# Weight slabs loaded two at a time, and two turns placed later, in a hybrid decoder layer on eight cores

## The chip, the cores and the metric

The kernel runs on the 8 cores of one Trainium2 chip. Each core computes 64 of the 512 rows of the output, with no traffic between cores. The metric is the device time of the slowest core in microseconds; three timed runs gave a median of 514.15 us (513.73 to 514.47).

## What is computed

One decoder layer of width 2048 on a sequence of 512 positions, everything in float32. Cut to what matters:

```python
h = rms_norm(x, norm_g)
q, k, v, g_attn, xr, g_lru, m_attn, m_lru = split(h @ w_in)          # w_in: 2048 x 10240
q, k = rms_norm(q per head), rms_norm(k per head)                     # 8 heads of 128
ya = attention(q, k, v) * silu(g_attn)
xr = causal_depthwise_conv(xr, conv_w) + conv_b                       # 4 taps
yb = rg_lru(xr) * silu(g_lru)     # r, i = sigmoid(xr_head @ w + b); a = exp(-8 r softplus(-lam));
                                  # h_t = a_t h_{t-1} + sqrt(1 - a_t^2) i_t x_t
merged = sigmoid(m_attn) * (ya @ w_up_attn) + sigmoid(m_lru) * (yb @ w_up_lru)
x = x + merged @ w_out
x = x + (p @ w_ple) * sigmoid(rms_norm(x, ple_norm_g) @ w_ple_gate + b)
```

With blocks of 256 and a choice of one past block of two, the attention here is plain causal attention.

## The kernel before

**Tiling.** Every weight matrix is cut into slabs of 128 partitions x 1024 float32 (512 KB, 4 KB per partition). There are 268 slabs in one fixed order (`SLABS`), and TensorE uses them one after another. The kinds:

- *unit* slabs (32): half of the 2048 x 128 weights of one head of xr or k. These products are over all 512 positions and are computed in a high and a low part (three matmuls of 128x512 for each 128 rows of weights, L601 to L603, 24 per slab). ScalarE rounds the slab into the high part (`split_hi`, L775), VectorE subtracts for the low part (`split_lo`, L943); both go into a ring of three. A unit slab's stage slot is free once it is split.
- *group* slabs: 128 rows x 1024 columns of the other matrices, for the core's own 64 positions (four matmuls, L611). They are spread between unit slabs as a filling: gl, q, ml, ga, ma, ub, then after the attention ua, out, ple, gate. A group's slot is free when TensorE is done with it (`slab_used`).
- *rows* slabs (8, the input by rows, also split) and *v* slabs (16), the attention's values, L624 to L637.

**Loads.** SyncE issues all loads in order (`LOADS`, 276 of them: 268 slabs and 8 slabs of the transposed input), each into a slot that `assign_slots` picked at build time: the one whose last slab is oldest. Thirteen slots (`stage`) exist from the start, others open as buffers die (`AREAS`): `tok` behind the q turn, `lru` behind `yb`, `late` (8 slots) when TensorE has used the slab LAST_HALF (number 121), `merged`, `x1g`, `own`, `soft`, and after the last rows slab `probs` and `ring` (6), then `px`. Ahead of each load SyncE waits for the slot's last slab; a slot has a semaphore of its own. Behind load `v 0` (slab 159) SyncE waits for the last scores and loads the core's x and the gate bias (L514 to L517).

**Steps.** What the engines do between slabs is an ordered list of steps for each slab (`STEPS`), the same for all engines, made from estimated times: `DONE_US` adds up 5.6 us for a unit slab and 0.95 for a group slab; `CHAIN_US` sets 14 us per head for the recurrent branch; `split_times` picks for each split slab the first free place at which the slab should have landed by `landed_us(w)`, which is 1.62 us times its load's number less 5.4. `later(w, us)` is the slab that many estimated microseconds behind slab w.

For each head of the recurrent branch: VectorE takes the unit (`xr_take`, L1009) and convolves (L1018); ScalarE and GpSimd split the result (`xc_split`, L868 and L577); TensorE does six gate matmuls (`gates`, L719 to L721); ScalarE two sigmoids, exp and tanh (`decay`, L877 to L882), and later a root (L889); VectorE the scan (L1030). Each engine goes through the steps strictly in order.

**The two turns.** `gl_turn` and `q_turn` are transposes on TensorE (four matmuls each, L652) of the gl and the q group once ScalarE and VectorE have taken them out of the bank (gl: L840 and L1049; q: L850, L1056, L1057, L852, L1063). They stand 6 and 8 estimated microseconds behind the last slab of their group.

Of the kernel before, what the change touches and what calls it, by code (L numbers as in the profile page):

```python
# [9 lines left out]
F32 = mybir.dt.float32  # L10
# [57 lines left out]
def make_schedule():  # L68
# [30 lines left out]
    for g in range(TAIL, len(GROUPS)):  # L99
# [15 lines left out]
W_ROW = {w: i for i, w in enumerate(w for w in range(NW) if SLABS[w][0] != "rows")}  # L115

# [37 lines left out]
for head in range(1, HEADS):  # L154
    CHAIN_US.append(max(DONE_US[UNIT_END[head]], CHAIN_US[-1] + 14))
YB_AT = when(CHAIN_US[-1] + 12+15)
SOFT_AT = later(LAST_UNIT, 16)
AREAS = [("stage", STAGES, None, None), ("lru", 3, YB_AT, None), ("late", 8, LAST_HALF, None),
         ("merged", 1, LAST_UNIT, GROUP_END[GROUP_OF["ua", 0]]), ("x1g", 1, LAST_UNIT, GROUP_END[GROUP_OF["out", 0]]),
         ("own", 1, GROUP_END[GROUP_OF["ma", 1]], None), ("soft", 2, SOFT_AT + 2, None),  # L160
         ("probs", 4, ROWS_AT[XT_SLABS - 1], None), ("ring", 6, ROWS_AT[XT_SLABS - 1], None),
         ("px", 2, V_AT[KC - 1], None), ("tok", 1, later(GROUP_END[GROUP_OF["q", 0]], 10), None)]
# [3 lines left out]
def assign_slots():  # L166


    slot_of, before, last_in = [], [], {}
    waiting = list(AREAS)  # L170
    for i, (what, n) in enumerate(LOADS):
# [3 lines left out]
        retired = {area for area, _, _, until in AREAS if until is not None and what == "w" and n > until}  # L175
        free = [s for s in last_in if s[0] not in retired]
        taken = min(free, key=lambda s: -1 if last_in[s] is None else last_in[s])
        slot_of.append(taken)
        before.append(last_in[taken])
        last_in[taken] = i  # L180
    return slot_of, before, last_in


SLOT, BEFORE, LAST_LOAD = assign_slots()
SLOTS = sorted(set(SLOT))
LOADED = [16 * SLOT[:load + 1].count(SLOT[load]) for load in range(len(LOADS))]
# [29 lines left out]
def make_steps():  # L216
# [72 lines left out]
def layer(nc, w_slabs, x_rows, xT, x_own_in, pT_own, cols_in, bias_in, w_gates_in, valid_in, out):  # L289
    ctx = ExitStack()  # L290
    with ctx:
# [6 lines left out]
        stage = sb("stage", [P, STAGES, SLAB])  # L298
# [9 lines left out]
        with nc.sbuf_tensor("merged_stage", [P, SLAB], F32) as merged_stage:  # L308
            pass
        merged = sb("merged", [P, KC, OWN])  # L310
        with nc.sbuf_tensor("x1g_stage", [P, SLAB], F32) as x1g_stage:
            pass
# [29 lines left out]
        lru_stages = sb("lru_stages", [P, 3 * SLAB + 2])  # L342
# [24 lines left out]
        with nc.sbuf_tensor("tok", [P, 2, SEQ], F32) as tok:  # L367
            pass
        tok_stage = sb("tok_stage", [P, SLAB])
# [27 lines left out]
        def slot(load):  # L397
            area, i = SLOT[load]
            if area == "lru":
                return lru_stages[:, i * SLAB:(i + 1) * SLAB]  # L400
            if area in ("merged", "x1g", "own", "tok"):
                return {"merged": merged_stage, "x1g": x1g_stage, "own": own_stage, "tok": tok_stage}[area][:, :]
            return {"stage": stage, "late": late_stages, "probs": probs_stages, "ring": ring_stages,
                    "px": px_stages, "soft": soft_stages}[area][:, i, :]
# [43 lines left out]

        def wait_loaded(engine, w):
            i = LOAD_OF["w", w]  # L450
            engine.wait_ge(loaded[SLOT[i]], LOADED[i])
# [24 lines left out]
        def _(sy):  # L476
            sy.dma_start(cols[:, :], cols_in).then_inc(cols_loaded, 16)
            for i, (what, n) in enumerate(LOADS):
                area, number = SLOT[i]
                if BEFORE[i] is None and number == 0:  # L480
# [12 lines left out]
                    if area in ("probs", "ring"):  # L493
                        sy.wait_ge(slab_used, ROWS_AT[XT_SLABS - 1] + 1)
                    if area == "px":
# [8 lines left out]
                if what == "x":  # L504
                    src = xT[n]
                else:
                    src = x_rows[SLABS[n][1]] if SLABS[n][0] == "rows" else w_slabs[W_ROW[n]]
                sy.dma_start(slot(i), src).then_inc(loaded[SLOT[i]], 16)  # L508
# [84 lines left out]
        def _(pe):  # L593
# [62 lines left out]
            for w in range(len(STEPS)):  # L656
                if w < NW:
# [4 lines left out]
                    else:  # L662
                        wait_loaded(pe, w)
                        slab = slot(LOAD_OF["w", w])
# [104 lines left out]
        def _(sc):  # L769
            def split_hi(w):  # L770
# [4 lines left out]
                sc.copy(w_hi[:, at % SPLITS, :], slot(LOAD_OF["w", w])).then_inc(w_hi_ready, 1)  # L775

            def x_hi(i):

                n = LOAD_OF["x", i]
                sc.wait_ge(loaded[SLOT[n]], LOADED[n])  # L780
                for c in range(PAIR):
                    k = i * PAIR + c
                    sc.activation(act[:, k, 0, :], slot(n)[:, c * SEQ:(c + 1) * SEQ], ACT.Identity,
# [417 lines left out]
```

## Time and profile before

| | |
|---|---|
| timed runs, median | 514.15 us (513.73 to 514.47) |
| profiled execution | 512.75 us; span of the slowest core 511.2 us |
| spans of cores 0 to 7 | 508.1, 506.2, 505.9, 511.1, 507.5, 505.3, 509.8, 511.2 us |
| granted TensorE clock, cores 0 to 7 | 0.990, 0.994, 0.996, 0.984, 0.995, 0.993, 0.988, 0.992 |
| busy, core 7 | TensorE 92%, its weight loads 52%, VectorE 36%, ScalarE 36%, GpSimd 10% |
| DMA | 148.14 MB, mean 290 GB/s |

The profile is that of core 7. TensorE's share of 92% is a mean over stretches that differ: nearly all of the time until 450 us, about two thirds behind it. The idle time of the other engines costs nothing by itself; it matters where TensorE waits for them.

### The profile page before, as it was taken

To read this page: it belongs to the slowest core of one execution; us is meant where nothing else is said; L and a number is where in the kernel's file an instruction comes from. 1 tells how busy PE (TensorE), PEld (TensorE's weight loads), DVE (VectorE), ACT (ScalarE), POOL (GpSimd) and SP (SyncE) were. 2 spreads that over 40 slices of the span, in tenths; PEclk is the share of its full clock that TensorE was granted. 3 is DMA by queue.
4 is the path that set the end of the run, shared out by engine and by line. 5 is a ranking of instruction groups with operands and counts; after the bars stand their busy time and mean duration, and the time that the engine had idled before them with its cause. 6 is when DMAs were issued, how large, how long until landed. Compare 5 with 4: busy or idle time off the path is not lost.

```text
span 511.2 us, 6560 instructions; the slowest of 8 cores (505.3 to 511.2 us)
## 1 busy us (share of the span) xinstructions
PE 470.3 (92%) x2205; PEld 266.5 (52%) x2205; DVE 184.4 (36%) x213; ACT 182.9 (36%) x232; POOL 50.0 (10%) x65
## 2 busy tenths in 40 slices
PE   0999998999799999999999999999999999986664
PEld 0775665555366556556556556348888633321110
DVE  1897472754493732631441024461110110110101
ACT  2883548738557561250250122443321100020100
POOL 1470222303122120000000000000000000000000
PEclk9999999899899999999999999999999999999999
DMA  6999997688669789989789899999999999999994
GB/s 182 350 334 327 295 303 252 173 255 255 205 218 297 247 226 287 347 274 292 262 228 310 263 307 345 286 333 340 343 311 335 337 334 312 332 349 305 339 346 155
DMA packets 41952, 148.14 MB, mean 290 GB/s; under 512 B 4800, under 2 KB 5952, under 8 KB 41920
## 3 DMA queue, kind: packets, MB, share of 16 engines
q1 hardware_dynamic: 40912, 146.80, 89.5%
q10 hardware_dynamic: 1008, 0.92, 0.7%
q8 instruction: 19, 0.31, 0.3%
q14 instruction: 13, 0.11, 0.1%
HBM read 147.18 MB, written 0.52 MB: 289 GB/s over the span
## 4 chain that ended last, share of the span: by engine, by line
PE 76%; DMA 9%; SPq 6%; ACT 4%; issue 2%; DVE 2%; ACTq 0%; DVEq 0%
PE bank L611 27%; PE bank L601 12%; PE bank L602 10%; PE bank L603 10%; SPq L508 6%; DMA own_stage<-w_slabs 4%; DMA stage<-w_slabs 3%; PE bank L624 3%; PE bank L637 3%; PE bank L626 3%; PE bank L625 3%; DMA stage<-xT 2%; PE bank L652 1%; PE bank L719 1%; ACT L881 1%
## 5 line engine op out<-in xcount | busy, mean ns | idle before, releaser
L601 PE MATMUL bank<-act,w_hl 128*128 128x512 f32 x256 | 104.2, 407 | 13.7 <-DVE act L951 13.7
L602 PE MATMUL bank<-act,w_hl 128*128 128x512 f32 x256 | 100.6, 393 | 0.0
L603 PE MATMUL bank<-act,w_hl 128*128 128x512 f32 x256 | 100.4, 392 | 0.0
L611 PE MATMUL bank<-stage,x_own 128*64 128x512 f32 x376 | 91.3, 615 | 0.0
L601 PEld LDWEIGHTS bank<-act,w_hl 128*128 128x128 f32 x256 | 48.5, 189 | 46.4 <-issue 37.1
L943 DVE TENSOR_TENSOR w_hl<-stage,w_hl 128x1024 fp32r<-128x1024 f32 x35 | 44.7, 1287 | 41.8 <-ACT w_hl L775 41.5
L603 PEld LDWEIGHTS bank<-act,w_hl 128*128 128x128 f32 x256 | 48.5, 189 | 10.6
L602 PEld LDWEIGHTS bank<-act,w_hl 128*128 128x128 f32 x256 | 48.6, 190 | 9.3 <-issue 0.2
L611 PEld LDWEIGHTS bank<-stage,x_own 128*64 128x64 f32 x376 | 24.5, 139 | 46.9 <-issue 46.9
L775 ACT CAST w_hl<-stage 128x1024 fp32r<-128x1024 f32 x35 | 36.1, 1039 | 29.2 <-DMA stage<-w_slabs 21.0
L1018 DVE SCALAR_TENSOR_TENSOR xc<-xr_pad,cols,xc 128x512 f32<-128x512 f32 x32 | 25.7, 804 | 3.9 <-DVE xr_pad L1009 1.4
L931 ACT ACTIVATE px<-bank,cols 128x512 f32<-128x512 f32 x16 | 11.0, 688 | 43.8 <-PE bank L626 43.8
L624 PE MATMUL bank<-probsT_hi,w_hl 128*128 128x512 f32 x64 | 25.7, 402 | 0.0
L625 PE MATMUL bank<-probsT_lo,w_hl 128*128 128x512 f32 x64 | 25.0, 390 | 0.0
L626 PE MATMUL bank<-probsT_hi,w_hl 128*128 128x512 f32 x64 | 24.9, 389 | 0.0
L877 ACT ACT_TABLE_LOAD x8 | 10.3, 1283 | 37.5 <-PE bank L721 35.9
L894 ACT ACTIVATE k_area<-k_area 128x512 f32<-128x512 f32 x8 | 5.0, 630 | 41.3 <-DVE k_area L1101 41.3
L1101 DVE TENSOR_TENSOR k_area<-bank,rstd 128x512 f32<-128x512 f32 x8 | 5.5, 689 | 39.6 <-PE bank L603 39.6
L581 POOL TENSOR_TENSOR scratch<-scratch,xc 128x512 f32<-128x512 f32 x8 | 11.3, 1415 | 69.1 <-ACT scratch L878 69.1
L1105 DVE RECIPROCAL s_own<-s_own 128x512 f32<-128x512 f32 x4 | 13.4, 3353 | 11.9 <-ACT s_own L901 11.9
L1084 DVE SCALAR_TENSOR_TENSOR gate_bias<-bank,x_rstd,gate_bias 128x512 f32<-128x512 f32 x2 | 1.5, 751 | 40.5 <-PE bank L611 40.5
L577 POOL TENSOR_TENSOR parts<-xc,parts 128x512 fp32r<-128x512 f32 x8 | 12.4, 1555 | 33.0 <-ACT parts L868 33.0
(220 smaller groups left out, 523.3 us busy)
## 6 DMA issues: line engine op xcount, KB each, us to landing
stage<-w_slabs SPq DMA_DIRECT2D x166, 512.0 KB, 8.9
late_stages<-w_slabs SPq DMA_DIRECT2D x29, 512.0 KB, 16.8
lru_stages<-w_slabs SPq DMA_DIRECT2D x20, 512.0 KB, 12.0
ring_stages<-w_slabs SPq DMA_DIRECT2D x12, 512.0 KB, 18.4
tok_stage<-w_slabs SPq DMA_DIRECT2D x9, 512.0 KB, 12.4
stage<-xT SPq DMA_DIRECT2D x8, 512.0 KB, 14.2
probs_stages<-w_slabs SPq DMA_DIRECT2D x8, 512.0 KB, 16.0
soft_stages<-w_slabs SPq DMA_DIRECT2D x6, 512.0 KB, 19.6
```

What stands on the lines that cost most here:

```text
L508: sy.dma_start(slot(i), src).then_inc(loaded[SLOT[i]], 16)
L601: pe.matmul(dst, hi, act[:, k, 0, :], start=k == 0, stop=False)
L602: pe.matmul(dst, hi, act[:, k, 1, :], start=False, stop=False)
L603: mm = pe.matmul(dst, lo, act[:, k, 0, :], start=False, stop=k == KC - 1)
L611: mm = pe.matmul(dst[a * OWN:(a + 1) * OWN, :], own, slab[:, a * SEQ:(a + 1) * SEQ], start=k == 0, stop=last)
L624: pe.matmul(dst, w_hi[:, split, part], probsT_hi[:, t, :], start=t == 0, stop=False)
L625: pe.matmul(dst, w_hi[:, split, part], probsT_lo[:, t, :], start=False, stop=False)
L626: mm = pe.matmul(dst, w_lo[:, split, part], probsT_hi[:, t, :], start=False, stop=t == TT - 1)
L637: mm = pe.matmul(v_acc[a * OWN:(a + 1) * OWN, i * P:(i + 1) * P], px[:, k % 4, i * P + a * OWN:i * P + (a + 1) * OWN], slab[:, h * P:(h + ...
L775: sc.copy(w_hi[:, at % SPLITS, :], slot(LOAD_OF["w", w])).then_inc(w_hi_ready, 1)
L943: dve.tensor_tensor(w_lo[:, at % SPLITS, :], slot(LOAD_OF["w", w]), w_hi[:, at % SPLITS, :].bitcast(F32), ALU.subtract).then_inc(w_split, 1)
L1018: dve.scalar_tensor_tensor(out=xc, in0=xr_pad[:, k + 1:k + 1 + SEQ], scalar=tap, in1=xc, op0=ALU.mult, op1=ALU.add).then_inc(conv_done, 1)
```

## The change

From the sixth slab on, loads carry two slabs each (1 MB, 8 KB per partition), into two slots that lie side by side in SBUF; the pair has one semaphore and is issued when both slots are free. 276 loads become 146: 12 single ones of the input and slabs 0 to 3 ahead, slab 4, 130 pairs (4 of them of rows slabs: 0/1, 2/3, 4/5 and 6/7 are loaded together, ahead of the v pairs used between them), and the last three slabs alone. `BESIDE` says which slot follows the last of one area in memory (stage 12 and tok, lru 2 and own, merged and x1g); a slot without a neighbour is left unused by pairs. The buffers are laid out anew for that. The six ring slots open in three twos, as the rows slabs 5, 6 and 7 that last used them are done. The weights and rows are laid out in pairs in DRAM by the host.

`gl_turn` moves from 6 to 12 estimated microseconds behind its group, `q_turn` from 8 to 14; the `tok` area opens accordingly later. In the step lists that puts `gl_turn` from behind slab 26 to behind slab 31, and `q_turn` from behind slab 47 to behind slab 50.

`landed_us` itself isn't edited, but it reads `LOAD_OF`, which now numbers loads of two. By it `split_times` places four splits earlier: slab 26 (`split_hi` from step 17 to 14, `split_lo` from 19 to 17), slab 31 (22 to 17, 22 to 19), slab 41 (31 to 29, 33 to 31) and slab 45 (36 to 31, 37 to 33). All other steps stand as before.

```diff
-LOADS = ([("w", 0), ("x", 0), ("w", 1)] + [("x", i) for i in range(1, XT_SLABS // 2)] + [("w", 2), ("w", 3)]
-         + [("x", i) for i in range(XT_SLABS // 2, XT_SLABS)] + [("w", w) for w in range(4, NW)])
-LOAD_OF = {what: i for i, what in enumerate(LOADS)}
+PAIRS_FROM = 5
+def make_loads():
+    first = ([("w", 0), ("x", 0), ("w", 1)] + [("x", i) for i in range(1, XT_SLABS // 2)] + [("w", 2), ("w", 3)]
+             + [("x", i) for i in range(XT_SLABS // 2, XT_SLABS)])
+    loads = [(item,) for item in first + [("w", w) for w in range(4, PAIRS_FROM)]]
+    loads += [(("w", w), ("w", w + 1)) for w in range(PAIRS_FROM, ROWS_AT[0], 2)]
+    for i in range(0, XT_SLABS, 2):
+        loads.append((("w", ROWS_AT[i]), ("w", ROWS_AT[i + 1])))
+        for k in range(0, 4, 2):
+            v = PAIR * (i - 1) + k
+            if v >= 0:
+                loads.append((("w", V_AT[v]), ("w", V_AT[v + 1])))
+    last = NW - 2 - (NW - V_AT[KC - 2]) % 2
+    loads += [(("w", w), ("w", w + 1)) for w in range(V_AT[KC - 2], last, 2)] + [(("w", w),) for w in range(last, NW)]
+    return loads
+LOADS = make_loads()
+LOAD_OF = {item: i for i, load in enumerate(LOADS) for item in load}
...
-         ("probs", 4, ROWS_AT[XT_SLABS - 1], None), ("ring", 6, ROWS_AT[XT_SLABS - 1], None),
-         ("px", 2, V_AT[KC - 1], None), ("tok", 1, later(GROUP_END[GROUP_OF["q", 0]], 10), None)]
+         ("probs", 4, ROWS_AT[XT_SLABS - 1], None), ("ring0", 2, RING_OF[0], None),
+         ("ring1", 2, RING_OF[1], None), ("ring2", 2, RING_OF[2], None),
+         ("px", 2, V_AT[KC - 1], None), ("tok", 1, later(GROUP_END[GROUP_OF["q", 0]], 16), None)]
...
+        age = {s: -1 if last_in[s] is None else LOAD_OF[last_in[s]] for s in last_in if s[0] not in retired}
+        if len(load) == 2:
+            at = min((s for s in age if BESIDE.get(s, (s[0], s[1] + 1)) in age),
+                     key=lambda s: max(age[s], age[BESIDE.get(s, (s[0], s[1] + 1))]))
+            taken = [at, BESIDE.get(at, (at[0], at[1] + 1))]
+        else:
+            taken = [min(age, key=lambda s: age[s])]
...
+BESIDE = {("stage", STAGES - 1): ("tok", 0), ("lru", 2): ("own", 0), ("merged", 0): ("x1g", 0)}
...
         if kind == "q":
-            at(later(e, 8), "q_turn")
+            at(later(e, 14), "q_turn")
         if kind == "gl":
-            at(later(e, 6), "gl_turn")
+            at(later(e, 12), "gl_turn")
...
-                if BEFORE[i] is not None:
-                    before, m = LOADS[BEFORE[i]]
+                for before, m in (BEFORE[item] for item in load if BEFORE[item] is not None):
...
-                sy.dma_start(slot(i), src).then_inc(loaded[SLOT[i]], 16)
+                sy.dma_start(slots_at(load[0], len(load)), src).then_inc(loaded[LOAD_SLOT[i]], 16)
```

## Rows read from the trace of the kernel before

**Rows 1.** The page, part 2: DMA share in tenths, 40 slices of 12.8 us.

```profile
DMA  6999997688669789989789899999999999999994
```

**Rows 2.** Windows: us, busy us (x) of PE, PEld, DVE, ACT, POOL; clock, DMA share, GB/s.

```profile
60.00:290.00 230.00, 225.35 (x958) 134.01 (x954) 104.36 (x120) 108.13 (x133) 30.56 (x25) 0.99 0.84 262
301.00:504.00 203.00, 186.46 (x1005) 93.47 (x1001) 37.09 (x42) 41.13 (x57) 0.00 (x0) 1.00 1.00 328
370.00:380.00 10.00, 10.00 (x76) 8.11 (x73) 2.45 (x2) 2.77 (x4) 0.00 (x0) 1.00 1.00 294
440.00:450.00 10.00, 10.00 (x48) 3.29 (x46) 0.60 (x1) 0.00 (x0) 0.00 (x0) 1.00 1.02 342
450.00:504.00 54.00, 38.60 (x150) 8.79 (x147) 3.67 (x6) 5.35 (x8) 0.00 (x0) 1.00 0.99 330
```

**Rows 3.** TensorE's waits, 20 to 340 us: waited for, us, times, longest.

```profile
PE bank L652 <- DVE tok L1063: 2.7, 1, 2.7
PE bank L652 <- DVE tok L1049: 1.9, 1, 1.9
```

**Rows 4.** Waits of SyncE's queue over the span.

```profile
SPq L447 <- PE bank L611: 200.0, 95, 9.3
...
SPq L514 <- PE bank L744: 11.0, 1, 11.0
```

**Rows 5.** TensorE's timeline: start, us, what, times, idle before it.

```profile
67.96 3.65 PE L611 MATMUL bank<-stage,x_own 128*64 128x512 f32 x16
...
89.00 0.63 PE L652 MATMUL bank<-ident,tok 128*128 128x128 f32 x4 [1.94 <-DVE tok L1049]
89.56 1.98 PE L611 MATMUL bank<-stage,x_own 128*64 128x512 f32 x4
91.47 0.80 PE L719 MATMUL bank<-parts,wg_hi 128*128 128x512 f32 x1
...
93.75 2.79 PE L611 MATMUL bank<-stage,x_own 128*64 128x512 f32 x12
...
136.86 0.63 PE L652 MATMUL bank<-ident,tok 128*128 128x128 f32 x4 [2.71 <-DVE tok L1063]
137.42 3.58 PE L611 MATMUL bank<-stage,x_own 128*64 128x512 f32 x8
...
146.52 0.39 PE L719 MATMUL bank<-parts,wg_hi 128*128 128x512 f32 x1
...
148.01 2.37 PE L611 MATMUL bank<-stage,x_own 128*64 128x512 f32 x10
```

**Rows 6.** ScalarE's timeline, heads 1 and 2.

```profile
78.81 1.28 ACT L877 ACT_TABLE_LOAD   x1 [9.38 <-PE bank L721]
...
84.85 1.04 ACT L775 CAST w_hl<-stage 128x1024 fp32r<-128x1024 f32 x1
...
87.79 0.61 ACT L868 CAST parts<-xc 128x512 fp32r<-128x512 f32 x1
```

**Rows 7.** GpSimd's timeline: low part of heads 2 and 5.

```profile
88.54 1.26 POOL L577 TENSOR_TENSOR parts<-xc,parts 128x512 fp32r<-128x512 f32 x1 [3.12 <-ACT parts L868]
...
141.55 1.70 POOL L577 TENSOR_TENSOR parts<-xc,parts 128x512 fp32r<-128x512 f32 x1 [9.95 <-ACT parts L868]
```

**Rows 8.** The loads of L508 issued from 60 to 290 us.

```profile
DMA to landing us min/median/max: 3.6/7.3/13.7
```

**Rows 9.** SyncE's timeline around LAST_HALF and the scores.

```profile
290.44 5.01 SPq L508 DMA_DIRECT2D late_stages<-w_slabs  x8
...
325.13 0.33 SPq L515 DMA_DIRECT2D x<-x_own_in  x1
```

**Rows 10.** Windows of 90 to 100 us, core 7 then core 1, columns as rows 2.

```profile
90.00:100.00 10.00, 10.00 (x37) 5.27 (x34) 8.39 (x10) 7.86 (x12) 2.18 (x2) 0.85 0.59 158
...
90.00:100.00 10.00, 10.00 (x46) 5.70 (x44) 8.33 (x8) 7.55 (x10) 3.91 (x3) 1.00 0.83 230
```

**Rows 11.** The page, part 3: packets, MB, share of 16 engines.

```profile
q10 hardware_dynamic: 1008, 0.92, 0.7%
```

More of the change, by code:

```diff
@@ L296, in sem @@
             return ctx.enter_context(nc.semaphore(name))
-        stage = sb("stage", [P, STAGES, SLAB])
+        with nc.sbuf_tensor("stages", [P, STAGES + 1, SLAB], F32) as stages:
+            pass
+        sb("stage", [P, STAGES, SLAB])
+        with nc.sbuf_tensor("tok", [P, 2, SEQ], F32) as tok:
+            pass
+        sb("tok_stage", [P, SLAB])
         with nc.sbuf_tensor("w_hl", [P, SPLITS, 2, SLAB], F32R) as w_hl:
@@ L395, in group_bank, with slots_at, slot @@
             return bank[2 + g % 2]
[L397 to L404, printed above, removed]
+        def slots_at(item, count):
+            area, i = SLOT[item]
+            i += {"tok": STAGES, "x1g": 1, "own": 3, "ring1": 2, "ring2": 4}.get(area, 0)
+            at = {"stage": stages, "tok": stages, "late": late_stages, "merged": mx_stages, "x1g": mx_stages,
+                  "probs": probs_stages, "px": px_stages, "soft": soft_stages, "lru": lru_stages,
+                  "own": lru_stages}.get(area, ring_stages)
+            return at[:, i:i + count, :].rearrange("p c n -> p (c n)")
+        def slot(item):
+            return slots_at(item, 1)
         loaded = {s: sem(f"loaded_{s[0]}{s[1]}") for s in SLOTS}
@@ L477, in _ @@
             sy.dma_start(cols[:, :], cols_in).then_inc(cols_loaded, 16)
-            for i, (what, n) in enumerate(LOADS):
-                area, number = SLOT[i]
-                if BEFORE[i] is None and number == 0:
+            for i, load in enumerate(LOADS):
+                what, n = load[0]
+                for area in (SLOT[item][0] for item in load if BEFORE[item] is None and SLOT[item][1] == 0):
                     if area == "lru":
@@ L1150, in lay_out_weights @@
 def lay_out_weights(w_in, w_up_attn, w_up_lru, w_out, w_ple_gate, w_ple):
-    w_slabs = np.empty((len(W_ROW), P, SLAB), np.float32)
-    for w, row in W_ROW.items():
+    w_slabs = np.empty((len(SINGLES), P, 1, SLAB), np.float32)
+    w_pairs = np.empty((len(PAIRS), P, 2, SLAB), np.float32)
+    places = [(w, slabs[i, :, a]) for slabs, loads in ((w_slabs, SINGLES), (w_pairs, PAIRS))
+              for i, load in enumerate(loads) for a, (_, w) in enumerate(load)]
+    for w, place in places:
         what, n, s = SLABS[w]
@@ L1157, in lay_out_weights @@
             part = w_in[s * SLAB:(s + 1) * SLAB, OFF[kind] + h * P:OFF[kind] + (h + 1) * P]
-            w_slabs[row] = part.reshape(HALF, P, P).transpose(1, 0, 2).reshape(P, SLAB)
+            place[:] = part.reshape(HALF, P, P).transpose(1, 0, 2).reshape(P, SLAB)
             continue
@@ L1162, in lay_out_weights @@
         col = OFF.get(kind, 0) + c * SLAB
-        w_slabs[row] = rows[k * P:(k + 1) * P, col:col + SLAB]
-    return w_slabs
+        place[:] = rows[k * P:(k + 1) * P, col:col + SLAB]
+    return w_slabs.reshape(-1, P, SLAB), w_pairs.reshape(-1, P, 2 * SLAB)
 def kernel(x, p, norm_g, w_in, q_norm_g, k_norm_g, conv_w, conv_b, lru_wr, lru_br, lru_wi, lru_bi, lru_lambda,
```

93 lines of the change are left out of this document (50 added, 43 removed).

## The prediction, made before the changed kernel was run

> **What bounds the kernel now.** I read four things in this order: the DMA row of the page, the windows, the two lists of waits, the timelines. The DMA row shows two regimes [rows 1]: tenths of 6 to 9 up to slice 23, then 9 to the end. By stretch [rows 2]: from 60 to 290 us the DMA engines are busy 0.84 of the time while TensorE is busy 225.35 of 230 us; from 301 to 504 us they are at 1.00 and move 328 GB/s. So TensorE sets the pace up to about 290 us (the loader waits for slots that TensorE frees), and from there the transfers do: from 450 to 504 us TensorE is busy only 38.60 of 54 us. The switch is the moment when TensorE ends the slab LAST_HALF: there SyncE issues eight loads into the `late` slots (start 290.44, [rows 9]), and from then the transfer stream has no hole until the last load. The end is therefore: the time at which TensorE reaches that slab, plus a fixed number of bytes at the streaming rate, plus about 7 us of last slab, gate and sum. Whatever moves TensorE before 290 us moves the end by as much; whatever moves it after 301 us is worth nothing (13 us and more of idle time stand there).
>
> Between 20 and 340 us TensorE waits only three times, two of them of size: 2.7 us for the q turn's operand and 1.9 us for the gl turn's [rows 3].
>
> **The two turns moved back.** *gl turn.* TensorE idles 1.94 us at 87 us (start 89.00, [rows 5]). Behind the stop the clock is at its lower level, 1.2 GHz, for a part of the time: the granted clock of 90 to 100 us is 0.85 on core 7 and 1.00 on core 1, which had the same stop [rows 10]. In microseconds: one slab of four matmuls takes 1.91 us (89.56 to 91.47) where four slabs take 3.65, 0.9 each; the six gate matmuls take 2.28 (91.47 to 93.75) where they later take 1.49 (146.52 to 148.01) [rows 5]. That is 1.0 + 0.8 = 1.8 us. The stop with its slow stretch costs 3.7 us. *q turn.* Idle 2.71 us, then two slabs in 3.58 us (start 137.42) instead of 1.8, less an overlap of 0.1: 2.7 + 1.7 = 4.4 us [rows 5]. Both together 8.1 us. The turns themselves (0.6 us each) stay.
>
> What is late next? The gate matmuls, which wait for GpSimd's `xc_split`. Head 2: without the stop TensorE reaches them at 87.1 + 0.9 = 88.0 us, but GpSimd ends at 88.54 + 1.26 = 89.8 [rows 7]. ScalarE feeds it [rows 6]; the new step order takes the cast of slab 31 (1.04 us at 84.85) out of ScalarE's way there, so it ends at 88.8. A new stop of 0.8 us. Head 5: TensorE would be at its gates at 134.1 (end of slab 47) less 2.9 gained so far (3.7 - 0.8), plus two slabs 1.8 and a unit slab 5.4 = 138.4. The chain to them goes through q: VectorE takes head 5 only when q is done, as its steps stand in that order, and GpSimd ends at 143.25 [rows 7]. This chain starts at ScalarE's sigmoids of head 4, earlier than now by those 2.9 and by an estimated 0.4 more (the cast of slab 45 no longer stands ahead of head 3's root, which they wait for), so it ends at 140.0: a new stop of 1.6 us. Together 2.4 us, net 8.1 - 2.4 = 5.7 us. A shorter stop can still bring a slow stretch (the 1.94 us one did on some cores and not on others, the 2.71 us one brings one here); two would give back 3.5 us, none nothing. I take 0.8: **4.9 us**.
>
> **Pairs and the step order (1 to 290 us).** The planner's `landed_us` multiplies the load's number by 1.62; with two slabs per load the numbers halve, and so the splits of slabs 26, 31, 41 and 45 move to earlier steps on ScalarE and VectorE, while their pair is issued only when the later of two slots is free. ScalarE's queue stands still behind such a cast: the sigmoids of the next head, which TensorE's gates wait for. Slab 31: its slots come free with slab 20, that is at 67.96 + 3 x 0.9 = 70.7 [rows 5]. A lone load lands 3.6 us after issue [rows 8]; half a megabyte more is 1.5 us at 342 GB/s [rows 2]. The pair before it (issued 68.9) lands at 74.0, this one at 77.1, its cast ends at 78.2. ScalarE has nothing to do before 78.81 anyhow (idle 9.38, [rows 6]): hidden by 0.6 us. Slab 41: by the same steps on the shifted times it lands at 99.6; ScalarE waits 2.6 us and head 3's gate operand comes at 102.9, wanted at 108.6: hidden. Slab 45: lands at 108.8, cast ends 109.8, the sigmoids may start at 110.1: hidden by 0.3 us. VectorE's half of such a split follows the cast and stands ahead of the next head's conv (estimated 4.3 us); begun at 79.5 instead of 72, it still ends 3 us before ScalarE's `xc_split` at 87.79 [rows 6]. Of slab 83 (its pair waits for slab 70) the cast comes an estimated 4.6 us later (a pair issued one slab later, and landing with its second half), and `yb` and the `lru` slots with it. The cover is the run-ahead: the loader waits 95 times for a slot, 200 us in all [rows 4], so a load is issued 13 slabs ahead; slabs 14 to 121 take 230 us, 2.1 each, so 28 us ahead, and it lands after a median of 7.3 [rows 8]: 20 us to spare. One stage slot has no neighbour until the `tok` slot opens at slab 65 and lies idle; that and the wait for two slots shorten the run-ahead by about a slab and a half, 2 to 3 us, also out of those 20. I take **0** for all, with 1 us gained (ScalarE gets free sooner) and 6.5 lost as the ends: the longest landing in the stretch is 13.7 us [rows 8] in place of my 6.5, less the 0.6 us of cover.
>
> **The stream (290 us on).** The pair 137/138 waits for the group slab behind LAST_HALF, and SyncE issues in order: `late` opens 0.9 us later and two slabs that were already under way are still to come, of which the idle DMA time before 290.44 pays for most: estimated cost 1.0 us. Later SyncE waits 11.0 us for the last scores [rows 4]; slab 160 is now issued ahead of that wait instead of behind it (start 325.13, [rows 9]), so the queue no longer runs low: that brings 0.9 us, a little over half a load of 1.5. Ring slots open two and one rows slab earlier; in the full stream slots are not what is waited for, so 0. Rate: half of the 16 small packets per load go; the row nearest for a small packet is the q10 queue, 1008 packets in 0.7% of 16 x 511 us [rows 11], 57 ns each; 64 pairs x 16 x 57 ns / 16 engines = 3.6 us at most, 0 at least if the memory and not the engines is the limit. Row length doubles to 8 KB: no row of this kernel shows what that does; the stream's own best and worst ten-microsecond windows, 342 and 294 GB/s [rows 2], bound it at 8 us gained (all at 342) and, half as far on the other side, 4 us lost. I take a gain of **0.7** for rate, a fifth of the small packets' price and nothing for the rows: the nearest row is the stream itself, whose engines are never idle.
>
> The Trainium skill speaks for more. "DMA: Bandwidth & Descriptors", section Bandwidth, asks for loads of 1 MiB or more, its fit being 2.0 us plus bytes over 436 GB/s; by it a 512 KB load runs at some 160 GB/s and a pair at 240. The trace doesn't agree: 512 KB loads run at 328 to 342 GB/s because a dozen are queued [rows 2]; by the row the sum stands, by the rule it would be rival B at its full price.
>
> **Sum.** Gained: 4.9 - 0 - 1.0 + 0.9 + 0.7 = 5.5 us. The profiled execution took 512.75 us (span 511.2 and 1.5 around it): it becomes 507.2. The timed runs have 514.15, 1.4 above the profiled one; I predict 514.15 - 5.5 = **508.7 us**. The cores that had only one slow stretch gain less (about 4) but end 4 to 6 us before core 7, so they don't take over.
>
> **Rivals.**
> A, the slower side: the early casts bind. If the pair of slab 31 lands at the slow end of the landings (13.7 us instead of 6.5), ScalarE comes 6.6 us late to head 1's sigmoids and head 2's gates stop TensorE as long; slab 45 the same again, 6.9 us. 508.7 + 13 = 522; one of the two alone gives 515.5. It decides as soon as the landing passes 8 us after issue. For it: cover of only 0.6 and 0.3 us. Against: the queue is short there (3.6 us for a lone load), the median landing 7.3 holds for singles behind three others. 0.12.
> B: the stream gets faster with long loads, to its best window of 342 GB/s: 203 us x (1 - 328/342) = 8.3 us, 508.7 - 7.6 = 501. TensorE could follow, it idles 15 us there. 0.13. The Trainium skill's "HBM Reference", section Specifications (TRN2), gives about 358 GB/s to each of two streaming cores; by it the most would be 17 us, where the best window here is 342.
> C: the stops only move: both new ones bring a slow stretch and last 1 us longer each: 5.7 - 3.5 - 2 = 0.2 us, 513.5. Half of that, 511.5. 0.15.
> D: the loads of two wait for slots after all, the run-ahead shrinks and the change does nothing in sum: 514. 0.05.
> The forecast: 0.55.
>
> **Numbers.** Low 502.5 (part of B left out), high 513.5 (A and part of D left out). A difference under 0.2%, 1 us, can't be told from none. Faster by more: forecast, B and most of C, 0.79; within: 0.09; slower: 0.12.
>
> **What would show it.** TensorE's waits between 20 and 300 us: none for the turns, two short ones before the gates of heads 2 and 5 (0.8 and 1.6 us); a third, or one over 2.5 us, is rival A or C. `late` slots issued at about 285 us on the slowest core. DMA share 1.00 from then and 328 to 333 GB/s; over 338 is rival B, under 322 makes me wrong on the other side. SyncE's wait for the scores still near 11 us, without a dip behind it. ScalarE's waits for w_slabs grow from 21 us by some 5.

## The result, and the profile after

The changed kernel took 516.17 us (median of 20 runs, 513.65 to 537.73) beside 513.62 us (20 runs, 512.05 to 516.02) of the kernel before: ratio 1.0045 [1.0026, 1.0063], 0.45% slower. The forecast was 508.7 us, range 502.5 to 513.5, with 0.79 for faster: wrong in sign, and outside its range. In some executions, whatever the kernel, two cores or a whole die run at a lower mean clock throughout (down to 0.82) and take longer; they are left out of all ratios (one of the 20 here), which leaves two runs for e10, three for f3, five for e9 and four or more for every other kernel. The profiled execution took 517.66 us, the span of the slowest core (core 6) is 516.1 us, core 7's is 513.6.

All times in the text by slab are worked out from the traces: a slab's end is the moment at which TensorE counts it as used; "H" is the time from the end of slab 26 to the end of slab 64 (heads 2 to 5), "T" from the end of slab 180 to the end of the span, both as the mean of the eight cores of one profiled execution. Before: H 88.8, T 108.1. After: H 92.5, T 105.3. Between slabs 64 and 121 both need 113.7 us. Between slabs 121 and 180 they need 112.2 and 113.6 us, for a reason that the last section shows, so T alone makes the end look better than it is: from slab 121 to the end of the span it is 220.4 us before and 218.9 after.

Part 2 of the page after (core 6), the DMA share in tenths of 40 slices:

```profile
DMA  6998888577657876687868789999999999999994
```

Windows of core 7 (us, busy us of PE, PEld, DVE, ACT, POOL, granted clock, DMA share, GB/s), against [rows 2, 10]:

```profile
60.00:290.00 230.00, 223.27 (x945) 132.43 (x944) 108.78 (x122) 109.91 (x133) 30.40 (x25) 0.98 0.75 256
301.00:504.00 203.00, 188.50 (x1014) 98.54 (x1012) 37.88 (x43) 41.63 (x57) 0.00 (x0) 0.98 1.00 338
90.00:100.00 10.00, 8.51 (x29) 4.36 (x30) 7.45 (x10) 8.32 (x11) 2.52 (x2) 0.83 0.34 118
140.00:150.00 10.00, 5.20 (x19) 3.90 (x18) 9.20 (x12) 2.71 (x4) 1.68 (x1) 0.88 0.58 179
```

TensorE lost 2 us of work up to 290 us, where a gain was forecast; the stream behind it runs at 338 GB/s where it ran at 328. TensorE's waits on core 7 from 20 to 340 us, against [rows 3]:

```profile
PE bank L759 <- POOL parts L617: 6.7, 2, 4.8
```

The turns (now L692) are gone from the list, and the gates (L759 to L761) have taken their place with more than the turns cost. TensorE's timeline of core 7 (start, us, what, idle before it), against [rows 5]:

```profile
88.48 1.08 PE L651 MATMUL bank<-stages,x_own 128*64 128x512 f32 x4
91.49 0.47 PE L759 MATMUL bank<-parts,wg_hi 128*128 128x512 f32 x1 [1.93 <-POOL parts L617]
...
93.10 4.39 PE L651 MATMUL bank<-stages,x_own 128*64 128x512 f32 x12
...
147.72 0.77 PE L759 MATMUL bank<-parts,wg_hi 128*128 128x512 f32 x1 [4.80 <-POOL parts L617]
148.28 0.63 PE L760 MATMUL bank<-parts,wg_hi 128*128 128x512 f32 x1
```

Head 2's gates stop it 1.93 us, head 5's 4.80 us, and a gate matmul behind the second stop takes 0.63 us instead of 0.39: the clock is at 1.2 GHz there. On all cores head 2's stop is 1.9 to 3.8 us and head 5's 4.1 to 4.8; cores 3, 5 and 6 have one of 0.9 to 1.4 us before head 4's as well. What the gates wait for is GpSimd's low part, [rows 7]:

```profile
89.98 1.26 POOL L617 TENSOR_TENSOR parts<-xc,parts 128x512 fp32r<-128x512 f32 x1 [1.93 <-ACT parts L907]
...
145.78 1.68 POOL L617 TENSOR_TENSOR parts<-xc,parts 128x512 fp32r<-128x512 f32 x1 [9.95 <-ACT parts L907]
```

It started 4.2 us later for head 5 than before (141.55), though nothing in the change was meant to delay it; 0.8 us of that was there already at slab 2, which this execution ended at 33.2 us instead of 32.4. ScalarE on core 7 shows where the delay enters, [rows 6]:

```profile
80.14 1.04 ACT L815 CAST w_hl<-stages 128x1024 fp32r<-128x1024 f32 x1 [8.35 <-DMA stages<-w_pairs]
81.20 1.28 ACT L916 ACT_TABLE_LOAD   x1
...
104.72 1.04 ACT L815 CAST w_hl<-stages 128x1024 fp32r<-128x1024 f32 x1 [4.15 <-PE bank L651]
...
105.67 0.61 ACT L907 CAST parts<-xc 128x512 fp32r<-128x512 f32 x1
...
114.64 1.04 ACT L815 CAST w_hl<-stages 128x1024 fp32r<-128x1024 f32 x1 [5.85 <-DMA stages<-w_pairs]
115.70 1.28 ACT L916 ACT_TABLE_LOAD   x1
```

The three casts are those of slabs 31, 41 and 45, moved early by the planner. ScalarE stands idle for the pair each time, and a step of the head chain follows at once behind each: the sigmoids (L916) of heads 1 and 3, the split of head 3's input (L907). (The releaser of the second wait is named as TensorE; the pair of slabs 41 and 42 landed at 104.6.) Not all of this idle time is a loss: before, ScalarE waited at the third place as well, but for the gates themselves:

```profile
113.02 1.28 ACT L877 ACT_TABLE_LOAD   x1 [8.88 <-PE bank L721]
```

Now head 3's sigmoids start at 115.70, 1.4 us behind the end of their gates on TensorE (114.27).

### The profile page after: what moved, and what is told of

Its sections match the earlier page's. It is cut to its first block, busy times and chain, and to the rows that moved or that the text cites. A ratio compares the mean times of both kernels' runs of the same rounds, so it can differ in the third digit from the quotient of the medians.

```text
span 516.1 us, 6432 instructions; the slowest of 8 cores (505.5 to 516.1 us)
## 1 busy us (share of the span) xinstructions
PE 473.6 (92%) x2205; PEld 272.5 (53%) x2205; DVE 188.6 (37%) x213; ACT 183.9 (36%) x232; POOL 50.1 (10%) x65
## 4 chain that ended last, share of the span: by engine, by line
PE 70%; DMA 12%; SPq 8%; ACT 3%; DVE 3%; issue 2%; POOL 1%; ACTq 0%; DVEq 0%; POOLq 0%
PE bank L651 24%; PE bank L641 10%; DMA stages<-w_pairs 10%; PE bank L642 9%; PE bank L643 9%; SPq L548 8%; PE bank L664 3%; PE bank L677 3%; PE bank L666 3%; PE bank L665 3%; DMA stages<-xT 2%; DVE xc L1056 1%; PE bank L692 1%; PE bank L759 1%; POOL parts L617 1%
## 5 line engine op out<-in xcount | busy, mean ns | idle before, releaser
L651 PE MATMUL bank<-stages,x_own 128*64 128x512 f32 x400 | 94.9, 610 | 0.0
L641 PEld LDWEIGHTS bank<-act,w_hl 128*128 128x128 f32 x256 | 49.0, 192 | 45.8 <-issue 36.4
L982 DVE TENSOR_TENSOR w_hl<-stages,w_hl 128x1024 fp32r<-128x1024 f32 x33 | 42.3, 1287 | 60.8 <-ACT w_hl L815 60.6
L815 ACT CAST w_hl<-stages 128x1024 fp32r<-128x1024 f32 x33 | 34.1, 1040 | 67.2 <-DMA stages<-w_pairs 54.2
L643 PEld LDWEIGHTS bank<-act,w_hl 128*128 128x128 f32 x256 | 49.0, 192 | 10.6
L642 PEld LDWEIGHTS bank<-act,w_hl 128*128 128x128 f32 x256 | 49.2, 192 | 9.5 <-issue 0.2
L651 PEld LDWEIGHTS bank<-stages,x_own 128*64 128x64 f32 x400 | 26.5, 139 | 52.0 <-issue 52.0
L1056 DVE SCALAR_TENSOR_TENSOR xc<-xr_pad,cols,xc 128x512 f32<-128x512 f32 x32 | 27.9, 872 | 3.9 <-DVE xr_pad L1047 1.4
L651 PE MATMUL bank<-stages,y_own 128*64 128x512 f32 x72 | 17.5, 627 | 0.8 <-ACT y_own L951 0.8
```

Of the source, the lines that this page charges most:

```text
L641: pe.matmul(dst, hi, act[:, k, 0, :], start=k == 0, stop=False)
L642: pe.matmul(dst, hi, act[:, k, 1, :], start=False, stop=False)
L643: mm = pe.matmul(dst, lo, act[:, k, 0, :], start=False, stop=k == KC - 1)
L651: mm = pe.matmul(dst[a * OWN:(a + 1) * OWN, :], own, slab[:, a * SEQ:(a + 1) * SEQ], start=k == 0, stop=last)
L815: sc.copy(w_hi[:, at % SPLITS, :], slot(("w", w))).then_inc(w_hi_ready, 1)
L982: dve.tensor_tensor(w_lo[:, at % SPLITS, :], slot(("w", w)), w_hi[:, at % SPLITS, :].bitcast(F32), ALU.subtract).then_inc(w_split, 1)
```

## The experiments

Ratios are to the kernel before on the same chip, with 95% intervals. H and T are as above. The experiments ran on four chips: one for e1 to e4, one for e5, e6, e7 and the second run of the changed kernel, one for e8, e9, e10 and "e7 again", and one for f1 to f3; "first chip" is that of the first comparison. H can be compared across them (e7: 84.6 and 84.7; the changed kernel: 92.5 and 91.8), T only with care (e7: 105.0 and 106.5).

| kernel | ratio | H | T | stops before the gates of heads 2 / 5, core 0 |
|---|---|---|---|---|
| before (first profile) | 1 | 88.8 | 108.1 | at the turns: 1.9 / 2.7 |
| changed (first chip) | 1.0045 [1.0026, 1.0063] | 92.5 | 105.3 | 2.1 / 4.1 |
| e1 late casts | 0.9956 [0.9942, 0.9970] | 86.3 | 106.4 | 2.0 / 1.9 |
| e2 turns alone | 0.9960 [0.9945, 0.9974] | 86.5 | 108.2 | 2.0 / 1.9 |
| e3 old turns | 1.0085 [1.0069, 1.0100] | 92.9 | 105.4 | at the turns: 3.5 / 5.5 |
| e4 early casts alone | 0.9943 [0.9931, 0.9955] | 86.3 | 107.8 | at the turns: 1.0 / 2.5 |
| e6 turns and early casts, single loads | 0.9896 [0.9866, 0.9927] | 84.9 | 107.1 | 1.0 / 1.7 |
| e7 the same, pairs from slab 65 | 0.9859 [0.9836, 0.9882] | 84.6 | 105.0 | 1.0 / 1.7 |
| e5 pairs alone | 0.9944 [0.9923, 0.9966] | 88.2 | 105.4 | at the turns: 1.9 / 2.7 |
| changed, again | 0.9965 [0.9939, 0.9990] | 91.8 | 104.8 | 3.2 / 4.8 |
| e8 only 26, 31 early | 0.9977 [0.9965, 0.9990] | 87.3 | 106.3 | 3.5 / 1.9 |
| e9 only 41, 45 early | 1.0046 [1.0025, 1.0066] | 91.3 | 105.3 | 2.0 / 4.8 |
| e7 again | 0.9891 [0.9872, 0.9910] | 84.7 | 106.5 | 1.0 / 1.7 |
| e10 pairs from slab 121 | 0.9888 [0.9861, 0.9916] | 84.3 | 106.2 | 1.0 / 1.7 |
| f1 remainders late | 1.0018 [1.0002, 1.0035] | 89.4 | 105.4 | 2.6 / 3.0 |
| f2 45 late | 0.9975 [0.9959, 0.9991] | 87.7 | 106.0 | 2.3 / 1.9 |
| f3 41 late | 1.0047 [1.0020, 1.0074] | 91.2 | 106.1 | 2.5 / 4.6 |

**e1: the casts back where they were.**

```diff
-    return 1.62 * LOAD_OF["w", w] - 5.4
+    return 1.62 * (w + XT_SLABS) - 5.4
```

> The changed kernel, but the planner's estimate of a slab's landing counts slabs again and not loads, so the casts of slabs 26, 31, 41 and 45 go back to the steps of the kernel before (7 to 7 us later by the plan); pairs and the late turns stay. Theory A (the early casts hold ScalarE, whose head chain then comes late at the gates): the stop before the gates of head 5 shrinks from 4.1-4.8 us to under 1.6 us, that of head 2 from 1.9-3.8 to under 1 us, slab 64 is done 4 to 6 us earlier, total 509.5 to 512. Theory P (the pairs' later landings or slot waits cost the time themselves): stops and total within 1 us of the changed kernel, 515 to 517. Theory C (a chain of fixed length: the turns' stops only move to the gates): head 5's stop stays above 3 us, total 514.5 to 516.5.

509.22 us beside 511.87. One line takes the loss away: H falls from 92.5 to 86.3, head 5's stop to 1.9 us. Head 2's is 2.0, about what core 0 had (2.1). So theory A holds for the time; the stops that it forecast were smaller, under 1.6 and under 1 us. TensorE's waits of core 0:

```profile
PE bank L759 <- POOL parts L617: 3.9, 2, 2.0
```

**e2: the turns alone** (single loads, the kernel before with the three estimates of the turns changed).

```diff
-            at(later(e, 8), "q_turn")
+            at(later(e, 14), "q_turn")
-            at(later(e, 6), "gl_turn")
+            at(later(e, 12), "gl_turn")
```

> The kernel before with single loads and its own casts, but the two turns (gl and q) six steps later as in the changed kernel. Theory A: the two stops at the turns are gone and the gates stop little, 3 to 5 us gained, total 508.5 to 511. Theory C (the stops only move): the gates of heads 2 and 5 stop for what the turns gave back, total 512.5 to 514. Theory P says nothing against a gain here: 508.5 to 511 as well.

509.72 us. H 2.3 us shorter than before, about half of the 4.9 forecast: the stops went from 4.6 us at the turns to 3.9 us at the gates. The rest of the gain is clock: before, a slow stretch of 3.4 us, at the clock's lower level, stands behind the q turn in the trace of every core; here no core has one behind head 5's gates. So rival C is half right: the stops moved, but only one of them still brings slow stretches, on five of eight cores. Waits of core 0:

```profile
PE bank L719 <- POOL parts L577: 3.9, 2, 2.0
```

**e3: the changed kernel with the old turns**, the two lines of e2 the other way round (the `tok` slot still opens late, as in the changed kernel).

> The changed kernel with both turns at their old steps; pairs and early casts stay. Theory A: the stops before the gates carry the late chain whatever the turns do; the turns' stops come back at about 68-88 us and 137-141 us and take over most of the gate stops, total 515.5 to 519. Theory C (the moved turns put the stop at the gates): no stop over 1 us before the gates, total 512.5 to 514.5. Theory P: the turns' gain of 4 to 5 us is lost on top, 519.5 to 521.5.

516.27 us beside 511.87; H 92.9, as long as with the late turns (92.5). The late chain holds TensorE at whichever of its products TensorE asks for first, here those of the turns; core 0:

```profile
PE bank L692 <- DVE tok L1101: 5.5, 1, 5.5
PE bank L692 <- DVE tok L1087: 3.5, 1, 3.5
```

**e4: the early casts alone**, single loads and old turns.

```diff
-    return 1.62 * LOAD_OF["w", w] - 5.4
+    return 1.62 * (w + XT_SLABS if w < 5 else XT_SLABS + 5 + (w - 5) // 2) - 5.4
```

> The kernel before (single loads, old turns) with only the casts and remainders of slabs 26, 31, 41 and 45 at the changed kernel's early steps. Single loads land earlier than pairs, so the cast of slab 31 waits less. Theory A: ScalarE waits on those casts and the head chain is 2 to 5 us late, total 515 to 518. Theory P (pairs alone cost) and theory C (turns alone): no change, 513.2 to 514.2.

508.88 us: faster, not slower, outside what each of the three theories had forecast, and theory A as I first held it falls. With single loads the early casts are a gain of 2.5 us in H. The gl turn's stop goes from 1.9 to 1.0, as the cast of slab 31 no longer stands ahead of the step on ScalarE that takes the gl group out of the bank:

```profile
PE bank L652 <- DVE tok L1063: 2.5, 1, 2.5
PE bank L652 <- DVE tok L1049: 1.0, 1, 1.0
```

**e6: both, with single loads**, e2's and e4's edits together. From here on theory A' stands in its place: early casts cost only because their slab comes in a pair.

> The kernel before with single loads, and both other parts of the change: the turns six steps later and the early casts of slabs 26, 31, 41 and 45. Theory A' (the early casts cost only because a slab that comes in a pair lands too late for them; alone they are a gain): the head chain is early, the gates of heads 2 and 5 stop under 1.5 us, 2 to 5 us faster than before, 507 to 510 us. Theory A as first held (early casts hold ScalarE in any case once the turns no longer give them slack): gates of head 5 stop 4 us or more, no faster than before, 512 to 517.

513.88 us beside 518.29, by its ratio at the upper end of what A' allows (1.0% or 5.4 us faster; the forecast was 2 to 5, and in microseconds this chip is slower for every kernel). Head 5's stop is 1.7 us, where under 1.5 was forecast. H 84.9, 3.9 shorter than before. Waits of core 0:

```profile
PE bank L719 <- POOL parts L577: 2.8, 2, 1.7
```

**e7: the changed kernel, pairs from slab 65 on, the same steps** (e4's line, and this one).

```diff
-PAIRS_FROM = 5
+PAIRS_FROM = 65
```

> The changed kernel with the same steps and the same early casts, but slabs 5 to 64 loaded one at a time; pairs begin with slab 65. Theory A' : slabs 31 and 45 land in time for their casts, the stops at the gates shrink as in the single-load kernel, and the stretch from slab 180 to the end keeps the pairs' 2 us: 505 to 508 us. Theory P (pairs late in the kernel cost: slot waits of two slabs, the late area): 1 us or more slower than the single-load kernel beside it. Theory A as first held: 511 to 516.

511.25 us beside 518.29, 1.4% faster: the steps of the changed kernel to the last one, and 30 loads more. From slab 121 to the end it takes 218.8 us, e6 beside it 220.9. It is the best kernel of the study with e10.

**e5: pairs alone** (e1's line and e3's).

> Pairs alone: the changed kernel with old casts and both turns at their old steps. Theory A': the head stretch (slab 26 to 64) is that of the kernel before to within 1 us (88 to 90 us in the mean of the cores), the end stretch (slab 180 to the end) is 1.5 to 3 us shorter, total 1 to 3 us faster than before, 509.5 to 511.5. Theory P (pairs cost in the head stretch whatever the casts do): slab 64 at least 2 us later than in the kernel before, total 512.5 to 516.

515.03 us beside 518.29. H is that of before (88.2 against 88.8). T is 2.8 shorter than in the first profile of the kernel before, but that was on another chip; beside the single loads of e6, on this one, it is 1.7 shorter. So the pairs as such cost the head chain nothing measurable as long as no cast is early, and they do help the stream.

**The changed kernel again**, unaltered, on e5's chip.

> The changed kernel once more, unaltered, beside the others. Every theory: 1.003 to 1.009 of the kernel before, the stops at the gates of heads 2 and 5 again about 2 to 4 us and 4 to 5 us; open is whether the stretches of a granted clock of 0.81 at 335, 415, 437 and 458 us are the kernel's (then they are here again and cost 1 to 2 us) or that run's (then they are gone).

517.26 us beside 518.29: 0.9965, not the 1.003 to 1.009 that I expected, although H (91.8) and the stops are again long. The expectation missed; the last section says how far this can be followed.

**e8 and e9: which pair of casts.**

```diff
-    return 1.62 * LOAD_OF["w", w] - 5.4
+    return 1.62 * (LOAD_OF["w", w] if w < 36 else w + XT_SLABS) - 5.4
```

> The changed kernel with only the casts of slabs 26 and 31 early; those of 41 and 45 go back to the steps of the kernel before. Theory A2 (the harm is done by the waits for the pairs of 41 and 45, 4 and 6 us in a row ahead of head 3's sigmoids; slab 31's wait of 8 us ends just before its engine's other work): slab 26 to slab 64 takes 85 to 87 us in the mean of the cores, as with all four casts late, head 5's stop 1.5 to 2 us; ratio to before 0.990 to 0.997. Rival A1 (slab 31's wait starts it, the rest follows): 90 us or more for that stretch, ratio 1.000 or above.

> The changed kernel with only the casts of slabs 41 and 45 early; 26 and 31 late. Theory A2: most of the loss is here, 90 to 93 us from slab 26 to slab 64, head 5's stop 3.5 us or more, 1 to 5 us slower than with all four late. Rival A1: 85 to 87 us, as fast as with all four late.

e8 (above; e9 has `w > 36`): 510.22 us, H 87.3 and ratio 0.9977, both a little over the ranges given. e9: 1.0046, H 91.3. Most of the harm is done by 41 and 45: 5.0 us of H over e1's 86.3, against 1.0 for 26 and 31. Waits of core 0, e8:

```profile
PE bank L759 <- POOL parts L617: 5.5, 2, 3.5
```

and e9:

```profile
PE bank L759 <- POOL parts L617: 7.8, 3, 4.8
```

Slab 31's wait makes head 2's stop longer (3.5 instead of 2.0 on core 0), but head 5's is 1.9 as in e1; those of 41 and 45 bring 4.8 there.

**f2 and f3: which of the two.** Only slab 45 back (f2), only slab 41 back (f3), with `w == 45` or `w == 41` in such a line.

> The changed kernel with only slab 45's cast and remainder back at their old steps; 26, 31 and 41 stay early. Theory 45 (its wait of 6 us alone does it): slab 26 to 64 in 86.5 to 88 us, ratio to before 0.992 to 0.999. Theory 41 (its wait, ahead of the split of head 3's input, does it): 90 to 93 us.

> The changed kernel with only slab 41's cast and remainder back at their old steps, those of 45 early, so that both casts now stand in one place ahead of head 3's sigmoids. Theory 45: the loss stays, slab 26 to 64 in 90 us or more, head 5's stop 3.5 us or more. Theory 41: 86.5 to 88 us.

f2: 0.9975, H 87.7. f3: 1.0047, H 91.2. Counted from e8's 87.3, with both late, slab 45 alone costs 3.9 us, slab 41 alone 0.4, both together 5.2 (the changed kernel). So it is slab 45 in the main. Core 0 of f2:

```profile
PE bank L759 <- POOL parts L617: 4.3, 2, 2.3
```

and of f3:

```profile
PE bank L759 <- POOL parts L617: 7.1, 2, 4.6
```

**f1: which queue.** The casts of 41 and 45 early, their remainders on VectorE late.

```diff
-                    place = (at_hi, at_lo)
+                    place = (at_hi, {41: 79.4, 45: 87.4}.get(w, at_lo))
```

> The changed kernel with the casts of slabs 41 and 45 on ScalarE still early, but their remainders on VectorE at the steps of the kernel before, behind head 4's convolution. Theory V (VectorE's queue carries the delay): head 5's stop falls to 2 us and slab 26 to 64 to 86 to 88 us. Theory S (ScalarE's queue carries it: head 3's sigmoids behind the cast of slab 45): 90 us or more, head 5's stop 3 us or more. By the rows of core 0 the two are close together: sigmoids 1.7 us late, the root's products 2.5 us late, so VectorE's share alone would be 0.8 us there.

Neither: 1.0018, H 89.4. It is 3.1 shorter than the changed kernel, which is the share of VectorE's remainders, and 2.1 longer than e8, in which both casts are late too, which is the share of ScalarE's casts. Both queues carry it (by H, across three chips).

**e7 again and e10: where pairs help.** e10 is e7 with `PAIRS_FROM = 121`.

> The kernel with the changed kernel's steps, single loads up to slab 64 and pairs from slab 65, once more beside the others. Theory A': ratio to before 0.984 to 0.991, slab 26 to 64 in 84 to 85.5 us, slab 180 to the end in 105 to 106 us.

> As the kernel with pairs from slab 65, but pairs only from slab 121 on. Theory S (the pairs' gain of 2 us comes in the saturated stream near the end alone): slab 64 to 121 unchanged at 113.7 us, slab 180 to the end 105 to 106 us, within 0.5 us of the kernel with pairs from slab 65. Rival (pairs between 65 and 121 build a lead that is spent later): 1 to 2 us slower than it.

e7: 506.57 us beside 511.45; T is half a microsecond over the range given. e10: 0.9888, H, the stretch to slab 121 and T all within 0.4 us of e7's (T, 106.2, just over its range). Pairs between slabs 65 and 120 bring nothing; the gain is the stream's.

## Why the prediction was wrong

**The turns' stops go: right.** None is left.

**New stops at the gates of heads 2 and 5, 0.8 and 1.6 us: right in place, too small in size.** With the casts out of play (e1, e2) they are 2.0 and 1.9 us; with single loads and early casts (e6) 1.0 and 1.7. The 0.8 of head 2 relied on the early cast of slab 31 leaving ScalarE in time, which the single load gives and the pair doesn't. Of the 4.9 us net, 2.3 came in H (e2).

**The early casts at 0 us: the step that failed.** They cost 6.2 us of H (92.5 against e1's 86.3), and 4.6 us of the time by the ratios (1.0045 against 0.9956, on two chips). On one chip, and with the same steps, the changed kernel stands 5.5 us behind e7, whose early slabs come one at a time (0.9965 against 0.9859). The bounds held it (6.5 lost), the value taken didn't, and rival A had only 0.12. Three things went wrong in it. First, the waits were measured against the wrong neighbour: I asked of each cast whether ScalarE's next step would be late, by 0.3 us of cover computed on core 7, and never asked the same of VectorE with the numbers of slab 45; f1 puts 3.1 us there. In the changed kernel the remainder of slab 45 (L982) stands ahead of head 4's `xr_take` (L1047) and convolution; core 0, ScalarE and VectorE after:

```profile
108.70 1.04 ACT L815 CAST w_hl<-stages 128x1024 fp32r<-128x1024 f32 x1 [6.13 <-DMA stages<-w_pairs]
...
109.85 1.23 DVE L982 TENSOR_TENSOR w_hl<-stages,w_hl 128x1024 fp32r<-128x1024 f32 x1 [4.90 <-ACT w_hl L815]
110.99 0.68 DVE L1047 TENSOR_TENSOR xr_pad<-bank,rstd 128x512 f32<-128x512 f32 x1
...
115.93 1.23 DVE L1061 TENSOR_TENSOR scratch<-scratch 128x512 f32<-128x512 f32 x1
```

and core 0 of "e7 again", the same steps with single loads up to slab 64 (its slab 2 ends 2.3 us later, at 32.4 instead of 30.1):

```profile
105.09 1.05 ACT L815 CAST w_hl<-stages 128x1024 fp32r<-128x1024 f32 x1 [2.21 <-DMA stages<-w_slabs]
110.44 1.28 ACT L916 ACT_TABLE_LOAD   x1 [4.30 <-PE bank L761]
...
106.24 1.22 DVE L982 TENSOR_TENSOR w_hl<-stages,w_hl 128x1024 fp32r<-128x1024 f32 x1 [0.98 <-ACT w_hl L815]
107.38 0.68 DVE L1047 TENSOR_TENSOR xr_pad<-bank,rstd 128x512 f32<-128x512 f32 x1
...
115.75 0.69 DVE L1061 TENSOR_TENSOR scratch<-scratch 128x512 f32<-128x512 f32 x1 [4.20 <-ACT scratch L921]
```

Counted from slab 2, the cast starts at 78.6 against 72.7 and head 4's input at 80.9 against 75.0; in e7 ScalarE then still waits 4.30 us for the gates themselves, and VectorE 4.20 us for ScalarE before the products of head 3's root (L1061). In the changed kernel those products wait for VectorE's own convolution: they start at 85.8 instead of 83.3 from slab 2. Second, the landings were 1 to 2 us short: counted from slab 2 I had 44.7, 67.2 and 76.4 for slabs 31, 41 and 45, and core 0, the fastest, has 46.3, 68.3 and 78.5. Third, the delay feeds itself: a longer stop at head 2 brings a slow stretch, so slots come free later, so the pair of 41 and of 45 lands later. Over the two traces of the changed kernel, the four cores without a slow stretch at head 2 needed 88.8 to 89.7 us for H, the twelve with one 91.1 to 96.3; in e1, with the casts late, the same stretch makes only 1.6 us of difference (85.5 against 87.1). That last link is read from the cores and not shown by an edit of its own.

Why a pair lands later is in SyncE's rows. The loads of slab 45, core 0 after (a pair) and then "e7 again" (alone):

```profile
L548 SPq DMA_DIRECT2D stages<-w_pairs x1: 327/327/327, 101.2 to 101.2; - x1
...
DMA to landing us min/median/max: 7.4/7.4/7.4
```

```profile
L548 SPq DMA_DIRECT2D stages<-w_slabs x1: 327/327/327, 100.7 to 100.7; - x1
...
DMA to landing us min/median/max: 4.2/4.2/4.2
```

From slab 2 that is issue at 71.1 against 68.3 (the slots of slabs 33 and 34 must be free, alone that of slab 32) and 7.4 against 4.2 us in flight: 2.8 + 3.2 = 6.0 us. My forecast priced the second slab at 1.5 us; it was 3.2. Rival A had set its mark at a landing 8 us after issue; on core 0 the pairs of slabs 31, 41 and 45 took 7.8, 6.0 and 7.4, so the mark itself was too high: the cast's place in the queues left no room for less. The planner meanwhile believed the opposite: numbering loads of two halved its estimate.

The casts of slabs 26 and 31, 0 us: nearly right, they cost 1.0 us (e8's 87.3 against e1's 86.3). The lead of the later ones (slab 83 on): right, as the equal 113.7 us to slab 121 show. ScalarE's waits for landing slabs grew from 21 us to 41 on core 7, where 26 were forecast.

**The stream, 0.6 us gained: right in sign, each term too small.** From LAST_HALF on, e2 (single loads) and e1 (pairs), same chip, core 0:

```profile
284.30:495.30 211.00, 195.38 (x1045) 99.35 (x1045) 37.81 (x43) 42.19 (x58) 0.00 (x0) 1.00 0.99 327
```

```profile
284.00:495.00 211.00, 193.56 (x1049) 101.17 (x1048) 37.81 (x43) 42.30 (x58) 0.00 (x0) 1.00 0.98 333
```

6 GB/s more over 211 us is 3.8 us; the last load lands 1.8 us sooner in the mean of the cores. The other 2 us is the smaller stock at LAST_HALF: 273 against 275 GB/s up to there, 0.7 MB. SyncE's next load came 1.1 us behind LAST_HALF and the first into `late` 1.5 us behind it, instead of at once (0.9 forecast). In T, on one chip, pairs bring 1.3 to 2.1 us beside single loads (e4 to e1 1.3, e6 to e5 1.7, e2 to e1 1.8, e6 to e7 2.1). The ratios of e1 and e2 don't tell them apart; those of e6 and e7 differ by 1.9 us. The Trainium skill's "DMA: Bandwidth & Descriptors", section Bandwidth, wants loads of 1 MiB; here the doubling brought 2% (333 against 327 GB/s), in its direction but small, in a stretch where the DMA engines were busy 0.99 of the time already.

SyncE's wait for the scores (core 7) is 10.4 us, without a dip in rate behind it, as forecast from [rows 4]:

```profile
SPq L481 <- PE bank L651: 262.3, 123, 14.6
...
SPq L554 <- PE bank L784: 10.4, 1, 10.4
```

**The sum.** Forecast -5.5, measured about +2.3 on the first chip: 7.8 apart. By the ratios, 4.6 of it are the early casts; the other 3.2 are the rest of the change, for which e1 gained 2.3 us instead of 5.5. In the means of the cores the casts weigh 6.2, the turns 2.6 and the stream -1 or so, which sum to the same 7.8 only by chance: a delay in H doesn't reach the end whole. On one chip e3 has 6.6 us more of H than e1 and a span 4.8 us longer in the mean; 0.8 of the difference is an earlier slab 2, the other 1.0 comes back behind slab 121 (217.7 against 218.7). "Whatever moves TensorE before 290 us moves the end by as much" was right but for that 1.0 us. The rivals: A happened, through slab 45 and not 31, and at 6.2 us (its 515.5 for one cast alone is close to 516.2); C happened in half; B didn't: core 7's window has 338 GB/s, but from LAST_HALF on core 0 has 333, and T gives 2 us and not 8.

## What to carry to other kernels

A planner that estimates arrival times from load numbers must be re-read when loads are merged: an input it reads (here `LOAD_OF`) changed its meaning, and the schedule moved with it although no line of the schedule did. Where an engine that takes its steps in order waits for a transfer, price the wait for every engine whose queue holds a step behind it, and for the worst core rather than the one profiled; a cover of 0.3 us is no cover. Merge loads only where the transfers are the bound: pairs from slab 121 on (e10) kept their 2 us and left the single loads' early landing to the part that waits for it. And a time taken from a late mark to the end says little where the stretch ahead of the mark has changed: T alone puts 1.3 us too much on the pairs (2.8 against 1.5 from slab 121 on).

## What the hardware showed beside this

The clock has a third value here. On the first chip, core 0 after, and on e1's chip, core 0 of e1, the same window:

```profile
335.00:350.00 15.00, 14.69 (x57) 9.75 (x58) 5.79 (x6) 4.66 (x6) 0.00 (x0) 0.82 1.03 377
```

```profile
335.00:350.00 15.00, 15.00 (x89) 11.71 (x86) 3.28 (x3) 4.63 (x6) 0.00 (x0) 1.00 1.01 354
```

A granted clock of about 0.81 for 3 to 20 us at a time, with TensorE busy throughout, between the levels of 2.4 and 1.2 GHz. It goes with the chip and not with the change: the single loads of e6 have it too, and e1 to e4 and e8 on, on other chips, don't; on e5's chip the kernel before has mean clocks of 0.960 to 0.981 in its timed runs, on the other chips of the experiments 0.992 to 0.994 in the median. One gap is left: the first profile of the kernel before shows none of it, the changed kernel's first profile 21 to 76 us on every core, and whether both were taken on one chip isn't known. It comes to two cores at once (0 and 1, 2 and 3, and so on). The Trainium skill's "TensorE: Matmul & The Clock Gate", section Seeing it yourself, tells of a limiter at 13/16 that takes a whole die once three of its cores are busy; these traces agree with the 13/16 but show pairs of cores with windows of their own, and chips without it. Its price: slabs 121 to 180 take 112.2 us without it (every core of e1) and 114.5 with it (core 0 after); behind slab 180 TensorE waits for the stream anyhow and gets it back: from slab 121 to the end e7 takes 218.8 us with it and 218.8 without it.

What stays open is the verdict by chip. The changed kernel came out at 1.0045 on the first chip and at 0.9965 on e5's; both have the third value of the clock. On e5's, cores 6 and 7 have it from 22 us on, and they decide: in the medians of the timed runs they take 516.3 and 515.6 us before and 511.6 and 513.7 changed, while the six others take 508.7 in the mean before and 510.8 changed. So on the six the change costs 2.1 us there too, and the better ratio comes from the other two. Why these gain isn't shown. A slower TensorE leaves the early casts more time, but the changed kernel's core 6 needed 88.8 us for H and core 7 92.4, under the same clock; what sets them apart is a slow stretch at head 2, which only core 7 has. No run of the changed kernel itself is on a chip without the third value; e9 and f3, which are, with the early cast of slab 45, have 1.0046 and 1.0047.

The half clock behind a stop isn't a matter of the stop's length alone: in e1 four of eight cores have a slow stretch of 3.4 us behind head 2's stop of 2.0 us and none has one behind head 5's of 1.9.
